# Eight-core hybrid encoder: the loads for the merge phase are requested at other places among the last groups of the branch passes

**Profiler page.** The page is one execution under the profiler, slowest core; times in us unless marked ns, Lnnn a source line. Parts: engine busy times, 40 slices in busy tenths (PEclk is TensorE's granted clock), DMA queues, the critical chain, the costliest instruction groups (busy, mean ns, idle before and its releaser), DMA issues.

```text
span 3518.2 us, 69478 instructions; the slowest of 8 cores (3490.6 to 3518.2 us)
## 1 busy us (share of the span) xinstructions
PE 3416.1 (97%) x21298; PEld 1677.2 (48%) x21298; DVE 1787.7 (51%) x3591; ACT 1572.1 (45%) x3003; POOL 226.4 (6%) x422
## 2 busy tenths in 40 slices
PE   6999999998999999999999999999989999999998
PEld 3455544444555555444444555444445555554443
DVE  2325763465555555345523277435645555553555
ACT  4423324564566666233330233255546666652222
POOL 1101110000000000001100011000000000000111
PEclk9999999999999999999999999999999999999999
DMA  8541046568765757645453201656595757655444
GB/s 182 177 102 37 31 103 120 125 138 183 188 173 157 182 147 175 181 130 173 138 139 101 66 31 43 131 105 148 125 201 165 188 149 172 158 153 163 154 159 159
DMA packets 313937, 488.29 MB, mean 139 GB/s; under 512 B 21264, under 2 KB 239600, under 8 KB 311280
## 3 DMA queue, kind: packets, MB, share of 16 engines
q1 hardware_dynamic: 228560, 416.61, 39.8%
q0 software_dynamic: 85024, 67.25, 13.9%
HBM read 416.77 MB, written 134.25 MB: 157 GB/s over the span
## 4 chain that ended last, share of the span: by engine, by line
PE 86%; DMA 7%; DVE 3%; issue 2%; SPq 1%; ACT 1%; DVEq 0%; POOL 0%; ACTq 0%; POOLq 0%
PE ps L814 18%; PE ps L836 15%; PE ps L825 9%; PE ps L828 6%; PE ps L1021 6%; PE ps L799 6%; PE ps L927 3%; PE ps L805 3%; PE ps L802 3%; PE ps L832 3%; PE ps L809 3%; PE ps L977 3%; DMA gb_d<-sb 2%; DMA sb<-ys_d 2%; PE ps L958 2%
## 5 line engine op out<-in xcount | busy, mean ns | idle before, releaser
L1093 ACT ACTIVATE sb<-ps 128x512 bf16<-128x512 f32 x832 | 494.8, 597 | 1215.3 <-PE ps L814 545.6
L814 PE MATMUL ps<-sb 128*128 128x512 bf16 x3072 | 731.5, 381 | 0.0
L836 PE MATMUL ps<-sb 128*128 128x512 bf16 x3072 | 696.9, 379 | 1.7 <-ACT sb L1075 1.6
L836 PEld LDWEIGHTS ps<-sb 128*128 128x128 bf16 x3072 | 291.1, 98 | 344.9 <-issue 24.5
L814 PEld LDWEIGHTS ps<-sb 128*128 128x128 bf16 x3072 | 289.4, 98 | 341.1 <-issue 20.0
L825 PE MATMUL ps<-sb 128*128 128x512 bf16 x1536 | 399.4, 382 | 25.9 <-DMA sb<-ys_d 25.9
L1415 DVE CUSTOM_DVE_ANT_0 sb<-ps,sb 128x360 f32<-128x360 f32 (+5 forms) x512 | 270.8, 566 | 202.8 <-PE ps L958 202.5
L1195 ACT ACTIVATE sb<-sb 128x360 bf16<-128x360 f32 (+5 forms) x512 | 313.1, 615 | 5.8 <-DVE sb L1415 5.0
L1283 DVE SCALAR_TENSOR_TENSOR sb<-sb,ps 128x512 bf16<-128x512 bf16 x256 | 175.8, 687 | 169.5 <-PE ps L825 167.2
L828 PE MATMUL ps<-sb 128*128 128x512 bf16 x1024 | 241.9, 379 | 0.0
L1021 PE MATMUL ps<-sb 128*128 128x512 bf16 x1024 | 231.1, 379 | 3.3 <-DVE sb L1457 3.3
(11 more groups left out here) (113 smaller groups left out, 3804.9 us busy)
## 6 DMA issues: line engine op xcount, KB each, us to landing
sb<-ys_d SPq DMA_DIRECT2D x208, 512.0 KB, 5.1
sb<-x SPq DMA_DIRECT2D x96, 512.0 KB, 4.4
sb<-hc_d SPq DMA_DIRECT2D x64, 540.0 KB, 9.5
ys_d<-sb SPq DMA_DIRECT2D x64, 512.0 KB, 3.5
sb<-w_in POOLq DMA_DIRECT2D x24, 1024.0 KB, 13.8
acc_d<-sb SPq DMA_DIRECT2D x64, 256.0 KB, 3.5
sb<-acc_d SPq DMA_DIRECT2D x16, 1024.0 KB, 6.8
x<-sb SPq DMA_DIRECT2D x32, 512.0 KB, 6.3
```

The costliest lines, as they stand in the source:

```text
L814: ins = e.matmul(out, lhsT=wl[:, k, p["d_"] * 128:(p["d_"] + 1) * 128], rhs=hT[:, k, cols], start=(k == 0), stop=(k == 7))
L836: ins = e.matmul(out, lhsT=w[:, k, g * 128:(g + 1) * 128], rhs=hT[:, k, cols], start=(k == 0), stop=(k == 7))
L1093: e.activation(out=th[p["th"]], in_=src, func=AF.Tanh, scale=0.5).then_inc(s_za, 1)
```

**Old kernel.**

| | before |
|---|---|
| median of 3 runs | 3518.53 us |
| profiled execution, time / span of its slowest core (6) | 3519.77 / 3518.2 us |
| spans of cores 0 to 7 | 3512.1, 3490.6, 3494.0, 3508.8, 3491.7, 3511.1, 3518.2, 3501.6 us |
| busy on core 6 | PE 3416.1 (97%), DVE 1787.7 (51%), ACT 1572.1 (45%), POOL 226.4 us (6%) |
| DMA | 488.29 MB, mean 139 GB/s |
| PE's waits for pass inputs from ys_d, whole span, core 6 | 25.9 us in 6 waits |
| the same at the end of the passes (1425 to 1500 and 3160 to 3240 us), cores 0 to 7 | 6.7, 7.8, 10.3, 10.7, 8.6, 10.2, 12.3, 10.6 us |
| core 6 by 10 us: 1450 to 1460, 1460 to 1470, 1470 to 1480 us | PE busy 10.00, 6.13, 7.24 us; granted clock 1.00, 1.00, 0.83; 254, 240, 362 GB/s |
| core 6 by 10 us: 3190 to 3200, 3200 to 3210, 3210 to 3220 us | PE busy 8.08, 6.25, 10.00 us; granted clock 1.00, 0.83, 0.83; 254, 268, 384 GB/s |

**Reference program.**

```python
def hybrid_layer(x, ...):                      # x: (8, 4096, 1024) f32
    h = rms_norm(x, norm_g)
    z = h @ w_in                               # 1024 -> 10240 columns
    a_val, qkv, c_in, d_in, br_gates, merge_logits = jnp.split(z, IN_SPLITS, axis=-1)
    ...
    y_a = fourier_mixer(a_val)
    y_b = neighborhood_attention(q, k, v, rpb)
    y_c = conv_module(c_in, conv_w, conv_b, conv_ln_g, conv_ln_b)
    y_d = spatial_gating(d_in, sgu_ln_g, sgu_ln_b, sgu_w, sgu_b)
    ys = jnp.stack([y_a, y_b, y_c, y_d], axis=2)
    ys = ys * jax.nn.silu(br_gates.reshape(B, T, N_BRANCH, BRANCH_WIDTH))
    proj = jnp.einsum('btnw,nwd->btnd', ys, w_branch)
    gates = jax.nn.sigmoid(merge_logits.reshape(B, T, N_BRANCH, D_MODEL))
    merged = jnp.sum(gates * proj, axis=2)
    return x + merged @ w_out

def reference(x, ...):
    for l in range(DEPTH):                     # 2 layers
        x = hybrid_layer(x, ...)
    return rms_norm(x, final_g)
```

**Modification.** Counted back from the end of the passes' groups, each load for the merge gets a place of its own; the first ysb block and w_branch stay where they are. Besides, the row sum waits once for the constants.

```diff
         ml = i2 + 4
         assert ml < len(groups) - 30
-        put(sides, ml, ("GL", l + 1), ("YB", l, 0), ("WB", l))
-        put(sides, ml + 4, ("WO", l), ("YB", l, 1), ("XL", 32 + 32 * l))
-        put(sides, ml + 8, ("XL", 33 + 32 * l), ("XL", 34 + 32 * l))
-        put(sides, len(groups) - 24 + 1, ("AI", l, 0))
-        put(sides, len(groups) - 24 + 8, ("AI", l, 1))
+        put(sides, ml, ("YB", l, 0), ("WB", l))
+        for back, tags in ((26, [("AI", l, 0)]), (20, [("WO", l)]), (17, [("YB", l, 1)]), (13, [("AI", l, 1)]),
+                           (9, [("GL", l + 1)]), (6, [("XL", 32 + 32 * l)]), (3, [("XL", 33 + 32 * l)]), (1, [("XL", 34 + 32 * l)])):
+            put(sides, len(groups) - back, *tags)
...
     def pe_rowsum(e, l):
+        e.wait_ge(s_const, 80)
         e.wait_ge(s_ws, 16 * (l + 1))
```

**Predicted.** TensorE sets the pace in the passes' last groups except for input waits; removing 12.3 us of waits and 4.3 us of slow clock gives 16.6 us on core 6, span 3501.6; predicted 3503.5 us, 8 in 10 between 3498 and 3512.

**After the run.** Change in run time: -0.42%.

The changed kernel takes 3504.04 us (median of 6 runs; the kernel before in the same session 3519.19 us); some runs of either kernel were disturbed and are left out of the comparison, which gives a ratio of 0.9958, 95% interval 0.9941 to 0.9975. The gain is 0.42%.

A forecast was written before the change was run, and what follows sets the result against it.

The forecast's parts named there:

- Waits at the passes' end: Last groups of the passes: TensorE's waits for pass inputs from ys_d, 12.3 us on core 6 over both layers, go.
- the whole early burst: Loads put ahead of the late pass input within some 9 us; inputs take 15.2 us to land, at worst 23.8.
- Its rival: First merge groups, both layers: TensorE waits some 10 us each for late w_out and x blocks; 3522 us; slower 0.02.
- The clock: After each long wait at the passes' end, granted clock 0.83 lengthens matmuls; 4.3 us on core 6 goes too.
- w_out moved to 20 groups before the end: GpSimd's w_out load: requested 26 us before the merge, wanted 26 us after its start, so 38.7 us still fit.
- The drain of the last inputs: SyncE's queue beside w_out: last inputs and ysb block, 1.5 MB at about 185 GB/s, need 8 us, have over 15.
- Which core sets the end: Core 6 falls to a span of 3501.6 us, core 0 comes to 3502 us; one of them sets the end.
- the sum on one core: Core 6: 12.3 us of input waits plus 4.3 us of slow clock, 16.6 us gained, to a span of 3501.6.

**Why the prediction was right.**

**The main cause.** In the last 60 us of the passes, once the attention is over, the kernel before asked for three x blocks of 512 KB that the merge wants only some 26 us after its start, while w_out (2 MB) was also loading. The pass inputs in the same queue then landed up to 23.8 us after their request, though TensorE wanted them after some 17 to 19 us, and it waited for them in each layer on each core: 77.2 us summed over 8 cores and 2 layers, 4.8 us a core and layer. In the changed kernel this sum is 0.0 us; with the x blocks and the norm gain moved alone, 2.2 us and a ratio of 0.9956; with the second ysb block and the accins moved instead, 74.2 us and 0.9993. Both halves are needed: with w_out alone held back and the x blocks in their old place, the sum is 0.0 us too, and the ratio 0.9952. The forecast of 3503.5 us met 3504.04 us.

**Waits at the passes' end: right.** It said all of them would go, 12.3 us on core 6. They went on all cores, and nothing came back: the merge's groups take 257.9 to 269.8 us before and after, with no waits. The prediction blamed the whole early burst (gain, two ysb blocks, three x blocks, w_branch and w_out); the runs single out the x blocks together with w_out. The second accin, which it counts among what moves behind the last input, was behind it before. Its rival, in which late loads hold up the merge, did not happen; for the x blocks that was tested, while w_out was not late in the changed kernel.

**The clock: right.** It added 4.3 us on core 6 for slower matmuls after each long wait. Its granted clock of 0.83 is a mean over 10 us; in shorter stretches core 6 of the kernel before shows the two levels: 1.00 (2.4 GHz) while TensorE is busy and in the 5.1 us that it then stands idle, 0.50 (1.2 GHz) when it goes on, and 1.00 again some 4 us later (columns: stretch and its length, busy us of PE, PEld, DVE, ACT and POOL, granted clock, DMA share, GB/s):

```profile
1465.00:1467.60 2.60, 2.60 (x13) 0.98 (x10) 1.11 (x2) 0.60 (x1) 0.00 (x0) 1.00 1.06 264
1467.60:1472.70 5.10, 0.03 (x1) 0.00 (x0) 0.00 (x0) 0.60 (x1) 0.00 (x0) 1.00 1.04 243
1472.70:1474.40 1.70, 1.64 (x4) 0.59 (x5) 0.00 (x0) 0.00 (x0) 0.00 (x0) 0.50 1.09 318
1474.40:1476.90 2.50, 2.50 (x9) 1.00 (x8) 1.11 (x2) 0.00 (x0) 0.00 (x0) 0.66 1.04 428
1476.90:1479.00 2.10, 2.10 (x12) 0.95 (x10) 0.71 (x2) 0.60 (x1) 0.00 (x0) 1.00 1.00 412
```

Cores 1 and 2, which have no other input waits before, show it: their passes are 6.7, 4.6, 7.2 and 7.2 us longer than the undisturbed 623.7 and 624.1 us, for waits of 4.8, 3.0, 4.9 and 5.4 us; the 1.6 to 2.3 us between them a layer are slower matmuls. Over all cores the passes of both layers got 14.75 us shorter a core, of which input waits are 82.4 / 8 = 10.3 us; the rest, 4.4 us, fits the clock.

**w_out moved to 20 groups before the end: wrong.** The prediction read it off the table. GpSimd does not walk with the matmul groups, and w_out is requested 0.94 us behind w_branch in both kernels (1441.90 us after, 47 us before the merge). The sum didn't depend on it, but that w_out would be in time from there was not tested by the change. It is a lever as strong as the one that was pulled: with a true wait that holds w_out to 20 groups before the end, and all else as before, the waits at the passes' end are 0.0 us, the merge has none either, and the ratio is 0.9952. There w_out, requested 25 us before the merge on core 0, landed 25.3 us later.

**The drain of the last inputs, 8 us with over 15 to spare: wrong size.** The prediction took 1.5 MB at 185 GB/s while w_out is under way. In the kernel before, loads of 512 KB landed 3.4 us apart there, which is 155 GB/s; and the first accin, 1 MB, which it named as standing ahead of an input, is not in its 1.5 MB. After the change the last six inputs on core 4 took 11.3 to 14.5 us. The one requested at 1459.81 us landed at 1474.3 us, and TensorE wanted it near 1475.0 us (worked out from the merge's start at 1488.79 us and 5.18 us a unit). The change has 0.7 us of margin there, not 7, and 0.1 to 4.0 us for the same input on all cores and layers; that none of them waited is partly luck. It is the input that the accin was moved ahead of: with the accins and the second ysb block moved alone, and the x blocks left early, TensorE waited 34.9 us (summed over cores and layers) for this input, which had cost nothing before.

**Which core sets the end: right in size only.** It named core 6 or core 0 at about 3502 us. In the profiled run core 6 came down to 3485.1 us and core 0 to 3479.6 us; core 4 set the end with 3502.3 us. The reason is the waits at the start of the passes (first 300 us), which the change does not touch and which fall on other cores in each run: 13.6 us on core 6 before, 10.5 us on core 4 after, 38.8 and 33.6 us in sum. Their cause was not looked into. A core with such waits in both layers sets the end before and after, and so the slowest core gained about as much (15.9 us) as the sum on one core promised (16.6 us). The prediction did not name these waits, so that the two numbers are this close is partly luck.

**A place of its own for each load: not what runs.** SyncE's last wait lets the gain and the three x blocks go within 2 us, and with the second accin put into one burst with them, right behind the last pass input, the waits at the passes' end are 0.4 us and the ratio 0.9951. What matters is that the x blocks stand behind the last pass input.

**What to carry to other kernels.**

A load that nobody needs for tens of microseconds is not free when the DMA engines are full: put prefetches for the next phase behind the last load that the present phase needs, and count the bytes that are requested and not landed ahead of each load with a deadline (here 3.4 us for each 512 KB). One burst behind that point cost nothing that shows here, and moving the x blocks to another engine's queue took off only about a third of the waits. Holding back a large load of another queue can do as much as moving the small ones. Check each moved load for the deadline load that it now stands ahead of. Look in the timeline whether a reordered request really moved: an engine that takes no part in the steps between two places in a schedule needs a wait of its own to be held back.

**What the runs showed of the hardware.**

- Requests of one queue of 512 KB landed in their order, 3.4 us apart (about 155 GB/s), while a 2 MB converting load of GpSimd's queue took 38.7 us beside them (kernel before, core 6). With that load held back they landed 1.6 us apart on core 0, and the inputs' median there fell from 11.8 to 8.4 us.
- The Trainium skill, page "DMA: Bandwidth & Descriptors", section "Queues, rings and completion order", says that each DMA engine takes its queues in turn, a packet at a time. The traces fit this: on a third queue (ScalarE's) the x blocks landed in a median of 11.2 us, one of them 4 us before a pass input that had been requested 4 us earlier, and w_out was stretched from 38.7 to 46.0 us.
- The same page, section "Rules for kernel authors", says that spreading DMAs over issuing engines does not help bandwidth. The trace agrees: with the x blocks on ScalarE's queue core 6 moved 279, 232 and 301 GB/s in the three stretches of 10 us from 1450 us on, and 254, 240 and 362 GB/s before. The waits at the passes' end still fell from 77.2 to 49.1 us, while the same blocks, and the gain, requested later left 2.2 us.
- After a wait of 5.6 us on core 4 of the changed kernel the granted clock was 0.50 (1.2 GHz) from 882.2 to 886.5 us, and 4 matmuls that take 1.03 us at full clock took 1.87 us.

```profile
882.23 1.87 PE L824 MATMUL ps<-sb 128*128 128x512 bf16 x4 [5.59 <-DMA sb<-ys_d]
```
